# Two-layer hybrid transformer plus one gated layer: the first gate/up block of each feed-forward computed one token tile at a time

## The chip, the cores and the metric

The kernel runs on one core of a Trainium2 chip. The metric is the device time of one execution, in microseconds (us); lower is better. All 256 tokens of one sequence and all three layers are computed by this one core.

## The reference, cut to what matters

The input is `x`, 256 tokens of 1024 features. Two layers of a first kind are followed by one layer of a second kind. The two kinds differ in their attention; both end in a gated feed-forward, and that is where the change lies:

```python
# layers 0 and 1
h = layer_norm(ALPHA * x + heads @ w_o, ln1_g, ln1_b)
ffn = (silu(h @ w_gate) * (h @ w_up)) @ w_down        # 1024 -> 2816 -> 1024
x = layer_norm(ALPHA * h + ffn, ln2_g, ln2_b)

# layer 2
x = x + ga_m * rms_norm(y, g_post_mix)                 # y = heads @ w_out
h = rms_norm(x, g_pre_ffn) * (1 + sc_f) + sh_f
gate, up = split(h @ w_gate_up, 2)
x = x + ga_f * rms_norm((silu(gate) * up) @ w_down, g_post_ffn)
```

All arrays are float32.

## The kernel before, in words

**Tiles.** The 256 tokens are two tiles of 128 (`TT = 2`, `P = 128`, `S = 256`; `t` is the tile). Tokens lie on partitions in `x` and `z`. For a product over features they must lie along the free axis, so each tile is transposed on TensorE (`to_columns`, L924) into two PSUM banks of four 128-feature chunks each (`u` = 0, 1), and the result goes to `xh` and `xl`, 128 x 8 chunks x 256 tokens.

**Split precision.** A product of two float32 matrices is made of three matmuls in the type float32r. Each operand is the sum of a rounded upper part and a remainder: `xh` and `xl` for activations, `wh` and `wl` for weights. The three are `xh*wh`, `xl*wh` and `xh*wl`. ScalarE writes the upper parts (L1436 for weights, L1447 for the columns), VectorE the remainders (L1666 for weights, L1678 or, in layer 2, L1682 and L1684 for the columns). In layer 2 ScalarE first applies the modulation to the columns (L1451).

**Weights.** SyncE loads each megabyte of weights into one of three slots of `raw` (L855 for gate and up) as soon as VectorE has finished the remainder that used the slot before. `wh` and `wl` have three slots too (`NW`): ScalarE may write slot n once TensorE has finished block n-3.

**Feed-forward.** `ffn(L)` on TensorE has 22 blocks (`NGU`). A block holds 128 gate and 128 up features. Weights are stationary (128 x 128), the moving operand is `xh` or `xl` with 256 columns, both token tiles at once: 2 (gate, up) x 8 chunks x 3 = 48 matmuls (L1001 to L1003) into one PSUM bank, gate in columns 0 to 255 and up in 256 to 511. After the 48th, ScalarE takes the silu and VectorE the product. In layers 0 and 1 VectorE also multiplies rows of `w_ada` meanwhile (L1731), whose megabyte loads share SyncE's queue (L875), and some blocks are followed by eight matmul records of one column (L988). The down product is L960, with 512 moving columns.

**Order around the change.** The output projection of attention (`heads_part`, L1317, 512 moving columns) is finished for tile 0 first, then for tile 1. In tile 1's last part, after its first half, TensorE transposes tile 0 (`mid_columns(L, 0)`). When tile 1's second half has been issued, `mid_columns(L, 1)` makes TensorE wait for tile 1's norm and transposes it; then comes `ffn(L)`, whose first block waits (`columns_ready`) for the columns of both tiles. On VectorE, `to_gates` goes through the tiles in order: for tile 0 the residual and statistics (L1692, L1694), the norm (L1703, L1706) with the power on GpSimd between them (L2298), the remainder of the first gate/up weights, the column remainders; then the same norm and columns for tile 1, and only then the remainders of the second and third gate/up weights. In layer 2 the norm consists of L1903, L1906 and L1775, with sums of squares on ScalarE (L1595, L1600).

Every engine runs its own program in order. A counter `full` is raised by TensorE after each filled bank, in an order that is planned once and is the same for all engines.

Of the kernel before, what the change touches and what calls it, by code (L numbers as in the profile page):

```python
# [23 lines left out]
P, S, TT, D = 128, 256, 2, 1024  # L24
KC = D // P
# [590 lines left out]
def program(nc, A, out):  # L616
    with ExitStack() as ctx:
        def sb(name, shape, dt=F32):
            return ctx.enter_context(nc.sbuf_tensor(name, shape, dt))
# [4 lines left out]
        ps = ctx.enter_context(nc.psum_tensor("ps", [P, 8, 512], F32))  # L624
# [7 lines left out]
        xh = sb("xh", [P, KC, S], F32R)  # L632
        xl = sb("xl", [P, KC, S], F32R)
# [113 lines left out]
        def ev(*name):  # L747

            if name not in events:
                events[name] = sem("ev_" + "_".join(map(str, name)))  # L750
            return events[name]
# [4 lines left out]
        def wait_done(eng, key):  # L756
            eng.wait_ge(done[U.eng[key]], U.mine[key])
# [126 lines left out]
        def _(pe):  # L884
# [3 lines left out]
            def fill(ins, key):  # L888
                filled[0] += 1
                assert U.full[key] == filled[0], key  # L890
                ins.then_inc(full, 1)

            def claim(key):

                if U.prev[key] is not None:
                    wait_done(pe, U.prev[key])
                return U.bank[key]

            def parts(item):

                m = SPLIT[item]
                pe.wait_ge(wl_ready, m + 1)
                return wh[:, m % NW, :], wl[:, m % NW, :]

            def columns_ready(name, L, t, u):
                if U.eng[name, L, t, u] == "dve":
                    wait_done(pe, (name, L, t, u))
                else:
                    pe.wait_ge(cols_ready, COLS[name, L] + 2 * t + u + 1)

            def leave(ins, item):
                use[0] += 1
                assert USED[item] == use[0]
                ins.then_inc(used, 1)

            mm = nc.tensor.matmul

            def to_columns(name, L, src, t):

                for u in range(2):  # L920
                    key = (name, L, t, u)
                    b = claim(key)
                    for c in range(4):
                        ins = nc.tensor.transpose(ps[:, b, c * P:(c + 1) * P], src[:, t, (4 * u + c) * P:(4 * u + c + 1) * P], ident)  # L924
                    fill(ins, key)
# [57 lines left out]
            def ada(q):  # L983

                b = claim(("ada", q))
                pe.wait_ge(ada_summed, 2 * q + 2)
                for c in range(4):
                    ins = mm(ps[:, b, c:c + 1], adasum[:, q % NSUM, c * P:(c + 1) * P], ones[:, 0:1], start=True, stop=True)  # L988
                fill(ins, ("ada", q))

            def ffn(L):
                for i in range(NGU):
                    a, b = (w.rearrange("p (v k n) -> p v k n", v=2, k=KC) for w in parts(("gu", L, i)))
                    bank = claim(("gu", L, i))
                    for v in range(2):
                        o = ps[:, bank, v * S:(v + 1) * S]
                        for k in range(KC):
                            if i == 0 and v == 0 and k % 4 == 0:
                                columns_ready("hT", L, 0, k // 4)
                                columns_ready("hT", L, 1, k // 4)  # L1000
                            mm(o, a[:, v, k, :], xh[:, k, :], start=k == 0, stop=False)  # L1001
                            mm(o, a[:, v, k, :], xl[:, k, :], start=False, stop=False)  # L1002
                            ins = mm(o, b[:, v, k, :], xh[:, k, :], start=False, stop=k == KC - 1)  # L1003
                    fill(ins, ("gu", L, i))
                    if L < 2 and i in ADA_GU:
                        ada(ADA_Q[L][ADA_GU[i]])
                product_rows("dn", "d", L, gh, gl, FC, lambda t, k: pe.wait_ge(gated_ready, FC * L + k + 1),
                             lambda i: ada(ADA_Q[L][ADA_DN[i]]) if L < 2 and i in ADA_DN else None,
                             (lambda: next_columns(L + 1, 0)) if L < 2 else None)

            def next_columns(L, t):

                if L:
                    pe.wait_ge(ev("norm2" if L < 2 else "norm_in", L - 1), t + 1)
                else:
                    pe.wait_ge(s_x[t], 16)
                to_columns("xT", L, z if L == 2 else x, t)

            def mid_columns(L, t):

                pe.wait_ge(ev("norm1", L), t + 1)
                to_columns("hT", L, z if L == 2 else x, t)
# [137 lines left out]
            def gain_rows():  # L1160

                pe.wait_ge(ev("mod"), 1)
                for v in range(2):
                    for h in range(2):
                        b = claim(("G", v, h))
                        for c in range(4):
                            k = 4 * h + c
                            ins = mm(ps[:, b, c * P:(c + 1) * P], aff[:, 2 + v, k:k + 1].broadcast_to([P, P]), ident, start=True, stop=True)
                        fill(ins, ("G", v, h))
# [155 lines left out]
            def mixer(L):  # L1325

                for stage, *a in ORDER[L]:
                    if stage == "win":
                        win_part(L, *a)
                    elif stage == "second" and L:  # L1330
                        next_columns(L, 1)
                    elif stage == "gains":
                        gain_rows()
                    elif stage == "idxT":
                        turn_index(*a)
                    elif stage == "lg":
                        index_logits(*a)
                    elif stage == "ckvT":
                        turn_compressed()
                    elif stage == "kd":  # L1340
                        latent_head_keys()
                    elif stage == "vd":
                        latent_head_values()
                    elif stage == "nT":
                        turn(*a)
                    elif stage == "cmp1":
                        compress_hidden(*a)
                    elif stage == "cmp1T":
                        turn_hidden()
                    elif stage == "cmpS":  # L1350
                        compressed_scores()
                    elif stage == "cmpT":
                        turn_compressed_probs()
                    elif stage == "cmpV":
                        compressed_values()
                    elif stage == "cmp2":
                        compress_out()
                    elif stage == "vectors":
                        vectors()
                    elif stage == "c":  # L1360
                        turn_latents(L)
                    elif stage == "uq":
                        latent_queries(L)
                    elif stage == "ukv":
                        latent_keys(L)
                    elif stage == "ab":
                        turn_heads(L, *a)
                    elif stage == "ct":
                        turn_latent_heads(L, *a)
                    elif stage == "flip":  # L1370
                        flip_bias(*a)
                    elif stage == "S":
                        scores(L, *a)
                    elif stage == "T":
                        turn_probs(L, *a)
                    elif stage == "V":
                        values(L, *a)
                    elif stage == "ht":
                        turn_outputs(L, *a)
                    elif stage == "wo":  # L1380
                        k, t = a
                        ins = heads_part(L, (k,), t)
                        if (k, t) == (1, 1):
                            leave(ins, ("wo", L, 0))
                heads_part(L, (5,) if L < 2 else (4, 5), 0)
                heads_part(L, (6, 7), 0)
                for i in (1, 2):
                    leave(heads_part(L, (2 * i, 2 * i + 1), 1), ("wo", L, i))
                heads_part(L, (6, 7), 1)
                mid_columns(L, 1)  # L1390
                ffn(L)


# [972 lines left out]
```

## Time and profile before

| | us |
|---|---|
| median of three runs | 1138.37 (1136.17 to 1141.06) |
| the profiled execution, its own time | 1137.21 |
| its span in the profile | 1135.4 |
| TensorE matmul busy | 1036.1 (91%) |
| TensorE weight load busy (overlaps matmul) | 924.7 (81%) |
| VectorE busy | 683.4 (60%) |
| ScalarE busy | 444.3 (39%) |
| GpSimd busy | 48.1 (4%) |
| mean granted TensorE clock | 0.961 of full speed |

Matmul records overlap: the start of one matmul follows that of the one before by less than the duration of a record. What a matmul costs in a stream is the distance between starts, and the duration is a latency. Where the profile shows a group such as `x8`, its time reaches from the first start to the last end. A float32 matmul (not float32r) leaves two records, a transpose one.

### The profile page before, as it was taken

The numbers are of one execution on the slowest core, as the hardware profiler recorded it, in microseconds if no ns is written. First come the engines' busy times: TensorE is split into PE (matmuls) and PEld (weight loads), VectorE is DVE, ScalarE is ACT, GpSimd is POOL, SyncE is SP. The second block draws the span as 40 slices with busy tenths as digits, with TensorE's granted clock in tenths as the row PEclk, the third lists the DMA queues.
The fourth block names the chain that finished last, engine by engine and source line by source line (L and its number), as shares of the span: only waits on it lengthen the run. The fifth ranks groups of instructions, "written<-read, shape, count | busy, mean of one in ns | idle before, by whom it ended". The sixth has DMA issues, their size and how long they took to land.

```text
span 1135.4 us, 16076 instructions
## 1 busy us (share of the span) xinstructions
PE 1036.1 (91%) x6560; PEld 924.7 (81%) x6560; DVE 683.4 (60%) x1264; ACT 444.3 (39%) x683; POOL 48.1 (4%) x70
## 2 busy tenths in 40 slices
PE   6999869999999899977999999789979859999996
PEld 5877659999988888756999988687756649999985
DVE  2656566777755755456777764756764545555543
ACT  3445324333333355424333333354444344333331
POOL 5100010000000200001000000100000000000000
PEclk8999998999999999898999999989987989999998
DMA  8643029988754554115998865453410026666550
GB/s 268 219 144 111 1 74 270 286 261 259 279 172 133 171 176 142 45 38 172 277 279 252 279 225 164 148 176 123 132 54 1 1 74 171 181 180 181 184 181 38
DMA packets 191274, 185.09 MB, mean 163 GB/s; under 512 B 7082, under 2 KB 160837, under 8 KB 191200
## 3 DMA queue, kind: packets, MB, share of 16 engines
q1 hardware_dynamic: 188288, 175.85, 50.4%
q0 software_dynamic: 2768, 7.87, 2.4%
q8 instruction: 53, 0.87, 0.3%
q10 hardware_dynamic: 144, 0.33, 0.1%
q14 instruction: 21, 0.17, 0.0%
HBM read 182.97 MB, written 1.06 MB: 162 GB/s over the span
## 4 chain that ended last, share of the span: by engine, by line
PE 79%; DVE 12%; ACT 5%; issue 2%; POOL 1%; DMA 1%; SPq 0%; POOLq 0%; DVEq 0%; ACTq 0%
PE ps L960 14%; PE ps L1001 11%; PE ps L1002 11%; PE ps L1003 11%; PE ps L1317 5%; PE ps L938 5%; PE ps L940 4%; PE ps L939 4%; PE ps L1045 3%; DVE wl L1666 3%; PE ps L1055 2%; ACT wh L1436 1%; DVE probs L1883 1%; ACT probs L1460 1%; PE ps L1080 1%
## 5 line engine op out<-in xcount | busy, mean ns | idle before, releaser
L1666 DVE TENSOR_TENSOR wl<-raw,wh 128x2048 fp32r<-128x2048 f32 (+5 forms) x147 | 319.6, 2176 | 219.2 <-ACT wh L1436 219.0
L1436 ACT ACTIVATE wh<-raw 128x2048 fp32r<-128x2048 f32 (+5 forms) x147 | 268.2, 1824 | 443.1 <-PE ps L1003 247.1
L1001 PE MATMUL ps<-xh,wh 128*128 128x256 f32 x1056 | 302.9, 287 | 3.3 <-DVE xl L1684 2.0
L1002 PE MATMUL ps<-xl,wh 128*128 128x256 f32 x1056 | 301.8, 286 | 0.0
L1003 PE MATMUL ps<-xh,wl 128*128 128x256 f32 x1056 | 301.6, 286 | 0.0
L1001 PEld LDWEIGHTS ps<-xh,wh 128*128 128x128 f32 x1056 | 204.6, 194 | 4.4 <-issue 4.4
L1002 PEld LDWEIGHTS ps<-xl,wh 128*128 128x128 f32 x1056 | 204.7, 194 | 0.0
L1003 PEld LDWEIGHTS ps<-xh,wl 128*128 128x128 f32 x1056 | 204.5, 194 | 0.0
L938 PE MATMUL ps<-wh,xh 128*128 128x384 f32 (+5 forms) x288 | 108.2, 376 | 16.4 <-DVE xl L1678 6.4
L940 PE MATMUL ps<-wh,xl 128*128 128x384 f32 (+5 forms) x288 | 102.1, 354 | 0.0
L939 PE MATMUL ps<-wl,xh 128*128 128x384 f32 (+5 forms) x288 | 102.0, 354 | 0.0
L1460 ACT ACTIVATE probs<-probs,nmx 128x128 f32<-128x128 f32 (+1 forms) x128 | 57.2, 447 | 99.0 <-DVE nmx L1886 99.0
L960 PE MATMUL ps<-wh,gh 128*128 128x512 f32 x264 | 84.1, 392 | 1.7 <-DVE modv L1659 1.7
L960 PE MATMUL ps<-wl,gh 128*128 128x512 f32 x264 | 83.4, 390 | 0.0
L960 PE MATMUL ps<-wh,gl 128*128 128x512 f32 x264 | 83.3, 389 | 0.0
L938 PEld LDWEIGHTS ps<-wh,xh 128*128 128x128 f32 x288 | 56.7, 197 | 29.2 <-issue 17.6
L1045 PE MATMUL ps<-ut 64*128 64x128 f32 (+5 forms) x256 | 62.1, 366 | 3.2 <-DVE nmx L1886 3.2
L1731 DVE SCALAR_TENSOR_TENSOR adasum<-adaw,cact,adasum 128x512 f32<-128x512 f32 x84 | 62.7, 746 | 0.2
L939 PEld LDWEIGHTS ps<-wl,xh 128*128 128x128 f32 x288 | 56.8, 197 | 2.8 <-issue 0.2
L940 PEld LDWEIGHTS ps<-wh,xl 128*128 128x128 f32 x288 | 56.5, 196 | 2.9
L960 PEld LDWEIGHTS ps<-wh,gh 128*128 128x128 f32 x264 | 49.1, 188 | 11.8 <-DVE modv L1659 2.1
L2298 POOL TENSOR_TENSOR rs<-va,half 128x1 f32<-128x1 f32 (+2 forms) x19 | 21.7, 1140 | 868.6 <-DVE va L1698 465.6
(254 smaller groups left out, 1191.1 us busy)
## 6 DMA issues: line engine op xcount, KB each, us to landing
raw<-in_w_down SPq DMA_DIRECT2D x33, 1024.0 KB, 5.0
adaw<-in_w_ada SPq DMA_DIRECT2D x24, 1024.0 KB, 7.1
raw<-in_w_gate SPq DMA_DIRECT2D x44, 512.0 KB, 4.4
raw<-in_w_up SPq DMA_DIRECT2D x44, 512.0 KB, 5.8
raw<-in_w_gate_up SPq DMA_DIRECT2D x44, 512.0 KB, 5.2
raw<-in_w_in SPq DMA_DIRECT2D x12, 768.0 KB, 4.5
raw<-in_w_in SPq DMA_DIRECT2D x8, 1024.0 KB, 5.1
raw<-in_w_o SPq DMA_DIRECT2D x8, 1024.0 KB, 5.0
```

The lines of the kernel that those rows point to most:

```text
L938: mm(o, xh[:, 4 * h + k, xs], a[:, k, :], start=h == k == 0, stop=False)
L939: mm(o, xh[:, 4 * h + k, xs], b[:, k, :], start=False, stop=False)
L940: ins = mm(o, xl[:, 4 * h + k, xs], a[:, k, :], start=False, stop=h == 1 and k == 3)
L960: ins = mm(ps[:, 2 * t + h, :], x3[:, k, xs], w3[:, k % 2, h * 512:(h + 1) * 512], start=k == 0 and w3 is a and x3 is sh, stop=k == nk - 1 ...
L1001: mm(o, a[:, v, k, :], xh[:, k, :], start=k == 0, stop=False)
L1002: mm(o, a[:, v, k, :], xl[:, k, :], start=False, stop=False)
L1003: ins = mm(o, b[:, v, k, :], xh[:, k, :], start=False, stop=k == KC - 1)
L1045: ins = mm(ps[:, b, a:e], ut[qp:qp + kk, qs, t * P:(t + 1) * P], keys, start=True, stop=True)
L1436: me.go(activation(wh[:, m % NW, 0:n], raw[:, ITEM[item] % NRAW, 0:n], ACT.Copy), wh_ready)
L1460: ins = activation(probs[:, k % 4, a:e], probs[:, k % 4, a:e], ACT.Exp, bias=nmx[:, k % 4, t:t + 1], accum_out=sums[:, SUMS_AT[L][j.group] ...
L1666: me.go(V.tensor_tensor(wl[:, m % NW, 0:n], raw[:, ITEM[item] % NRAW, 0:n], wh[:, m % NW, 0:n].bitcast(F32), ALU.subtract), wl_ready)
L1731: me.go(V.scalar_tensor_tensor(out=o, in0=w, scalar=cact[:, k:k + 1], in1=o, op0=ALU.mult, op1=ALU.add), ada_summed if n == 3 else None)
```

## The change

On TensorE alone, the first of the 22 blocks of each layer is computed in two halves of 128 moving columns, tile 0 and then tile 1. `mid_columns(L, 1)` moves from before `ffn(L)` to between the halves. The two halves write the same PSUM bank, gate and up of each tile in their old places, and the bank is still handed over after the last matmul. Blocks 1 to 21, and the other engines' programs, are unchanged. It applies to all three layers.

```diff
                 for i in range(NGU):
                     a, b = (w.rearrange("p (v k n) -> p v k n", v=2, k=KC) for w in parts(("gu", L, i)))
                     bank = claim(("gu", L, i))
-                    for v in range(2):
-                        o = ps[:, bank, v * S:(v + 1) * S]
-                        for k in range(KC):
-                            if i == 0 and v == 0 and k % 4 == 0:
-                                columns_ready("hT", L, 0, k // 4)
-                                columns_ready("hT", L, 1, k // 4)
-                            mm(o, a[:, v, k, :], xh[:, k, :], start=k == 0, stop=False)
-                            mm(o, a[:, v, k, :], xl[:, k, :], start=False, stop=False)
-                            ins = mm(o, b[:, v, k, :], xh[:, k, :], start=False, stop=k == KC - 1)
+                    for t in range(TT) if i == 0 else (None,):
+                        if t:
+                            mid_columns(L, 1)
+                        n = S if t is None else P
+                        c = (t or 0) * P
+                        for v in range(2):
+                            o = ps[:, bank, v * S + c:v * S + c + n]
+                            for k in range(KC):
+                                if t is not None and v == 0 and k % 4 == 0:
+                                    columns_ready("hT", L, t, k // 4)
+                                mm(o, a[:, v, k, :], xh[:, k, c:c + n], start=k == 0, stop=False)
+                                mm(o, a[:, v, k, :], xl[:, k, c:c + n], start=False, stop=False)
+                                ins = mm(o, b[:, v, k, :], xh[:, k, c:c + n], start=False, stop=k == KC - 1)
                     fill(ins, ("gu", L, i))
@@
                 heads_part(L, (6, 7), 1)
-                mid_columns(L, 1)
                 ffn(L)
```

## Rows read from the trace of the kernel before

**Rows 1.** The page's chain that ended last: shares of the span by engine, by line.
```profile
PE 79%; DVE 12%; ACT 5%; issue 2%; POOL 1%; DMA 1%; SPq 0%; POOLq 0%; DVEq 0%; ACTq 0%
```

**Rows 2.** TensorE's waits: line, releaser: us in total, times, longest us.
```profile
PE ps L924 <- DVE x L1706: 12.4, 2, 6.2
```

**Rows 3.** Timeline of TensorE, layer 0: start us, us, engine, line, operation [idle before].
```profile
160.93 1.04 PE L924 MATMUL ps<-cst,x 128*128 128x128 f32 x8
162.96 0.39 PE L1317 MATMUL ps<-wh,xl 128*128 128x512 f32 x1
169.54 1.97 PE L924 MATMUL ps<-cst,x 128*128 128x128 f32 x8 [6.20 <-DVE x L1706]
172.16 0.55 PE L1001 MATMUL ps<-xh,wh 128*128 128x256 f32 x1 [0.65 <-DVE xl L1678]
...
180.23 0.28 PE L1001 MATMUL ps<-xh,wh 128*128 128x256 f32 x1
```

**Rows 4.** The same, layer 1 and then layer 2.
```profile
523.84 1.97 PE L924 MATMUL ps<-cst,x 128*128 128x128 f32 x8 [6.19 <-DVE x L1706]
...
534.82 0.28 PE L1001 MATMUL ps<-xh,wh 128*128 128x256 f32 x1
...
923.34 1.09 PE L924 MATMUL ps<-cst,z 128*128 128x128 f32 x8 [1.74 <-DVE z L1775]
...
934.34 1.97 PE L924 MATMUL ps<-cst,z 128*128 128x128 f32 x8 [8.52 <-DVE z L1775]
938.33 0.55 PE L1001 MATMUL ps<-xh,wh 128*128 128x256 f32 x1 [2.02 <-DVE xl L1684]
...
945.71 0.28 PE L1001 MATMUL ps<-xh,wh 128*128 128x256 f32 x1
```

**Rows 5.** Timeline of VectorE: column remainders, layer 0's two tiles and weights, then layer 2's tile 0.
```profile
162.20 1.29 DVE L1678 TENSOR_TENSOR xl<-ps,xh 128x512 fp32r<-128x512 f32 x2 [0.90 <-ACT xh L1447]
...
171.33 0.69 DVE L1678 TENSOR_TENSOR xl<-ps,xh 128x512 fp32r<-128x512 f32 x1 [1.84 <-ACT xh L1447]
...
172.79 4.49 DVE L1666 TENSOR_TENSOR wl<-raw,wh 128x2048 fp32r<-128x2048 f32 x2
...
926.03 0.69 DVE L1684 TENSOR_TENSOR xl<-scratch,xh 128x512 fp32r<-128x512 f32 x1
```

**Rows 6.** Timeline of TensorE, one matmul of 256 columns and the next.
```profile
172.51 0.41 PE L1002 MATMUL ps<-xl,wh 128*128 128x256 f32 x1
172.73 0.41 PE L1003 MATMUL ps<-xh,wl 128*128 128x256 f32 x1
...
192.83 0.28 PE L1001 MATMUL ps<-xh,wh 128*128 128x256 f32 x1
192.95 0.28 PE L1002 MATMUL ps<-xl,wh 128*128 128x256 f32 x1
```

**Rows 7.** Timeline of TensorE, shorter float32 matmuls, two records each.
```profile
109.80 0.39 PE L1077 MATMUL ps<-proj,pT 128*128 128x128 f32 x2
110.03 0.39 PE L1080 MATMUL ps<-proj,pT 128*128 128x128 f32 x2
...
123.99 0.33 PE L1077 MATMUL ps<-proj,pT 128*128 128x64 f32 x2
124.16 0.39 PE L1080 MATMUL ps<-proj,pT 128*128 128x64 f32 x2
```

**Rows 8.** Stretches: us; busy us of PE, PEld, DVE, ACT, POOL; PEclk, DMA share, GB/s.
```profile
150.00:152.00 2.00, 0.75 (x3) 0.66 (x4) 1.20 (x1) 0.00 (x0) 0.00 (x0) 1.00 0.00 0
...
167.00:168.00 1.00, 0.00 (x0) 0.00 (x0) 0.76 (x1) 0.00 (x0) 1.00 (x1) 0.51 0.00 0
...
177.00:178.00 1.00, 1.00 (x9) 1.00 (x9) 0.27 (x1) 0.00 (x0) 0.00 (x0) 0.87 1.10 321
...
376.00:380.00 4.00, 4.00 (x20) 3.86 (x18) 1.87 (x2) 0.27 (x1) 1.32 (x2) 0.67 0.75 213
```

**Rows 9.** Waits of ScalarE, 172 to 290 us, layer 0's feed-forward.
```profile
ACT wh L1436 <- PE ps L1003: 72.1, 19, 6.5
```

## The prediction

> **What bounds the kernel now.** I read the page's chain first: 79% of the span is TensorE's work and 12% VectorE's [rows 1]. So a change must either shorten TensorE's own stream or close a gap in it. Next I read TensorE's waits, where the reader sees the gaps by cause. At the top stands the transpose that waits for a tile's norm, L924 on L1706, twice, up to 6.2 us [rows 2]. The timeline shows where they lie: idle 6.20 us in layer 0, 6.19 in layer 1, 8.52 in layer 2 (there on L1775), each just ahead of the transposes of tile 1, and a second, smaller wait of 0.65, 0.65 (same form in layer 1) and 2.02 us between these and the first gate/up matmul [rows 3, 4]. These are the waits for tile 1's norm. Last the granted clock: it falls from 1.00 to 0.50 within the gap (2.4 to 1.2 GHz), at 167.0 us, 3.8 us after TensorE fell idle, and is back only at about 177.2 [rows 8]. Thus some 23 of the first block's 48 matmuls run at 0.22 us apiece instead of 0.12 [rows 6].
>
> In the feed-forward itself ScalarE, which starts each block's weights, waits for TensorE and for nothing else, 19 times in 118 us [rows 9]: TensorE sets the pace. Hence what the first block gains or loses reaches the end undiminished.
>
> **The change part by part.**
>
> *Removed from in front of the block: the wait for tile 1's norm.* Tile 0's columns are there early. In layer 0 TensorE has issued the last matmul of the projection at 162.96, which at 512 columns takes it to about 163.2. The two column remainders end at 162.89 and 163.49 (162.20 plus 0.69, and plus 1.29) [rows 3, 5], and by the other waits TensorE starts some 0.14 us after such an end (172.16, from the remainder that ended at 172.02). So tile 0's half can begin at 163.2. Its weight remainder comes before both in VectorE's program, so it is no later. In layer 2 the first remainder ends at 926.72 (926.03 plus 0.69) [rows 5], and the half begins at 926.86.
>
> *Added: 48 more matmuls.* 96 of 128 columns replace 48 of 256, each with a weight load of its own. Their price r is the number that decides, and the trace has no float32r matmul under 256 columns. From below: two float32 records with 64 columns and a full weight load take 0.17 us to the next start, 0.085 a record [rows 7]; a weight load can hardly come faster. From above: a true float32 matmul of 128 columns takes 0.23 us, for both its records [rows 7]; that is what r would be if the fast type lost its advantage on short operands. Between them: one float32 record of 128 columns takes 0.11, and so does a transpose of 128 (eight in 1.04 us, less the last one's latency of 0.27, over seven) [rows 3, 7]. A float32r matmul is one record too, with an equal 128 x 128 load of four-byte weights, and it streams at most as long. I take r = 0.11. A half then costs 48 x 0.11 = 5.3 us and both 10.6, against 48 x 0.12 = 5.8 for the undivided block at full clock [rows 6]: 4.8 us more work per layer.
>
> The Trainium skill ("TensorE: Matmul & The Clock Gate", sections "LDWEIGHTS" and "Back-to-back issue gap") speaks against splitting in the same way: a weight load takes its number of columns over 1.2 GHz, 107 ns here, twice the 53 ns in which 128 columns stream, so halving the moving columns does not halve the time. It also gives about 81 ns for a stream of load and matmul pairs of 128 columns, without naming float32r. By 107 ns a half would take an estimated 5.1 us, by 81 ns 3.9; no row here has such a matmul, so neither is tested.
>
> *Moved: tile 1's transposes, behind tile 0's half.* VectorE's and GpSimd's work on tile 1's norm does not wait for TensorE, so the norm ends when it did. The queues move as follows: on SyncE's and GpSimd's nothing is passed; ScalarE's third gate/up split and VectorE's second and third remainders stand behind tile 1's columns, and these come no later than before as long as tile 0's half ends before the norm.
>
> Layer 0: the half ends at 163.2 + 5.3 = 168.5, a second before 169.54, where the transposes start as before. TensorE has then been idle for 1.0 us instead of 6.2, so I take the clock as full. At full clock tile 0's transposes, from 160.93, gave a first remainder at 162.89; with 0.14 that is 2.10 us [rows 3, 5], where tile 1's took 2.62 at half clock (169.54 to 172.16) [rows 3]. This latency stays in the open: the other half is already spent. Tile 1's half starts at 169.54 + 2.10 = 171.64 and ends at 176.9. Before, block 1 started at 180.23 [rows 3]. Gain 3.3 us.
>
> Layer 1: 523.84 + 2.10 + 5.3 = 531.2 against 534.82 [rows 4]. Gain 3.6 us.
>
> Layer 2: the half runs 926.86 to 932.2 and the transposes still start at 934.34 [rows 4]. That leaves 2.1 us idle, 1 us of transposes, and another 2.5 us or so of waiting, since at full clock the columns are ready 3.52 us after the transposes start (923.34 to 926.86 for tile 0 [rows 4, 5]). If the clock stays full, tile 1's half starts at 937.86 and ends at 943.2, against 945.71: gain 2.5. If it falls, the start is 938.33 as before, some 16 matmuls run in 3.4 us at 0.21 each (the half-clock distance of [rows 6], and at half clock the transposes too are 0.21 apart), the other 32 in 3.5: end 945.2, gain 0.5. Rows speak both ways: a 2.2 us gap with little around it left the clock at 1.00 near 151 us, yet from 375 us on one of equal length was followed by 2.6 us at 0.50 (mean 0.67 over 376 to 380) [rows 8]. I take 1.3.
>
> *At no cost:* the two new semaphore waits per tile, hidden in waits that exist. The second block's weights: their remainder ended at about 175.1 before (VectorE took 4.49 us for two of them from 172.79 [rows 5]) and can only come earlier, while block 1 wants them at 176.9. Without that cover each microsecond late would be one lost. The megabyte loads come up to 3.6 us nearer to their use, but in this stretch ScalarE never waited for a load, always for TensorE, 3.8 us on average (72.1 over 19) [rows 9]; were that cover gone, a block would be late by what its load is.
>
> **Sum.** 3.3 + 3.6 + 1.3 = 8.2 us. The profiled execution took 1137.2 (span 1135.4 and 1.8 around it), giving 1129.0; it lies 1.2 below the median of 1138.4, so against that I forecast 1130.2.
>
> **The rivals.**
>
> *A: the short matmul is slow (the other side).* If a float32r matmul of 128 columns costs the 0.225 us of a float32 one, a half takes 10.8 us. Layer 0: 163.2 to 174.0, transposes, start at 176.1, end at 186.9 against 180.23, a loss of 6.7; layer 1, by the same count from 517.65 (523.84 less its idle 6.19), 541.3 against 534.82, a loss of 6.5; layer 2, 926.86 to 937.7, plus 3.5 for transposes and columns, plus 10.8, 952.0 against 945.71, a loss of 6.3. In all 19.5 slower: 1157.9. It decides from r of about 0.14: there the halves cost what idle and clock give back. For it: every float32r matmul here has 256 columns or more, so nothing vouches for the short ones. Against it: at 256 to 512 columns the distances follow one column per clock (0.12 and 0.23), with no sign of a second regime.
>
> *B: the gaps that remain still bring the half clock.* TensorE waits about 1.0 us, transposes, and waits 1.2 more in layers 0 and 1. If the clock falls there as well, each pays 16 matmuls at 0.10 more plus a slower transpose, about 2 us: gains 1.3, 1.6 and 0.5, or 3.4 in all, 1135.0. For it: the fall at 375 us followed a short gap [rows 8]. Against it: near 151 us a longer gap kept 1.00 [rows 8].
>
> *C: the fast end.* r = 0.085: halves of 4.1 us, each layer 1.2 better, full clock in layer 2: 8.2 + 3.6 + 1.2 = 13.0 faster, 1125.4. The 81 ns of the page named above would give about the same.
>
> **How the numbers follow.** The forecast (r from 0.10 to 0.12) has 45%, A 35%, B 12%, C 8%. The forecast's own range is 1127 to 1133. Less than 0.5% (5.7 us) cannot be told from no change. Faster by more: C, and nearly all of the forecast, 0.50; the low end of the forecast and B make 0.14 for the same; A makes 0.36 slower. As 35% lie at 1158, the range must reach there: 1125 to 1160.
>
> **What would show it.** In the changed profile: the distance between L1001 to L1003 starts at 128 columns (0.11, or 0.225 under A); TensorE idle ahead of tile 1's transposes of about 1.0, 1.0 and 2.1 us, none under A; the wait for the column remainders between the transposes and tile 1's half grown from 0.65 to about 1.2 us; the clock at 1.00 from 160 to 180 us; block 1 starting 3.3 us earlier relative to the end of the projection in layer 0. I am wrong if r is above 0.12, if the clock falls in layers 0 or 1, or if later blocks give back the lead by waiting for weights.

## The result, and the profile after

| | before | after |
|---|---|---|
| median, same chip | 1138.24 us (1136.17 to 1141.06, 6 runs) | 1154.09 us (1141.66 to 1158.19, 6 runs) |
| profiled execution, its own time | 1137.21 | 1153.91 |
| its span | 1135.4 | 1152.1 |
| TensorE matmul busy | 1036.1 | 1072.9 |
| mean granted clock | 0.961 | 0.950 |

The ratio is 1.0117 (95% interval 1.0091 to 1.0142): slower. The kernel was 15.9 us slower by the medians, and its runs spread over 16.5 us where the kernel before spreads over 5.

In the new file the gate/up matmuls are L1005 to L1007, the projection is L1321. First TensorE's waits (line, releaser: total us, times, longest), which answer to [rows 2]:

```profile
PE ps L924 <- DVE x L1709: 1.8, 2, 0.9
PE ps L924 <- DVE z L1778: 1.7, 1, 1.7
```

The waits for tile 1's norm are gone or short: two of 6.2 us became two of 0.9, and layer 2's 8.52 has no row (the 1.7 is tile 0's wait in layer 2, 1.74 before [rows 4]). So the change does what it says. Now the timeline of TensorE in layer 0, which answers to [rows 3]:

```profile
163.82 0.39 PE L1321 MATMUL ps<-wh,xl 128*128 128x512 f32 x1
...
164.22 0.27 PE L1007 MATMUL ps<-xh,wl 128*128 128x128 f32 x1
164.33 0.27 PE L1005 MATMUL ps<-xh,wh 128*128 128x128 f32 x1
...
170.40 1.09 PE L924 MATMUL ps<-cst,x 128*128 128x128 f32 x8 [0.88 <-DVE x L1709]
172.47 0.48 PE L1005 MATMUL ps<-xh,wh 128*128 128x128 f32 x1 [0.97 <-DVE xl L1681]
172.74 0.42 PE L1006 MATMUL ps<-xl,wh 128*128 128x128 f32 x1
172.96 0.41 PE L1007 MATMUL ps<-xh,wl 128*128 128x128 f32 x1
...
182.77 0.52 PE L1005 MATMUL ps<-xh,wh 128*128 128x256 f32 x1
...
186.01 0.28 PE L1005 MATMUL ps<-xh,wh 128*128 128x256 f32 x1
```

Tile 0's half has starts 0.11 us apart, as forecast. Tile 1's half begins 2.07 us after the transposes start (2.10 forecast). But its matmuls are 0.21 apart, all 48 of them: 10.3 us instead of 5.3. Block 1, 256 columns wide, starts at half clock too and reaches the 0.12 distance only near 186.0. The stretches of the same trace (columns as in [rows 8]), of layer 0, then layer 1, then layer 2:

```profile
170.00:172.00 2.00, 1.09 (x8) 0.85 (x8) 0.62 (x2) 0.91 (x2) 1.11 (x2) 1.00 0.09 12
172.00:174.00 2.00, 1.53 (x7) 1.54 (x8) 2.00 (x3) 1.97 (x2) 0.00 (x0) 0.56 0.90 229
...
182.00:184.00 2.00, 2.00 (x11) 2.00 (x11) 0.00 (x0) 0.99 (x1) 0.00 (x0) 0.50 1.10 344
186.00:188.00 2.00, 2.00 (x19) 2.00 (x18) 1.93 (x4) 0.60 (x2) 0.00 (x0) 1.00 0.27 65
...
529.00:531.00 2.00, 2.00 (x19) 2.00 (x18) 2.00 (x1) 0.86 (x1) 0.00 (x0) 0.91 0.93 338
531.00:533.00 2.00, 2.00 (x12) 2.00 (x11) 2.00 (x2) 0.00 (x0) 0.00 (x0) 0.50 0.31 86
...
940.00:942.00 2.00, 2.00 (x13) 2.00 (x12) 1.68 (x3) 1.19 (x1) 0.25 (x1) 0.56 0.00 0
958.00:960.00 2.00, 2.00 (x12) 2.00 (x11) 0.00 (x0) 0.00 (x0) 0.00 (x0) 0.50 1.19 298
```

The PEclk column is what to read. In layer 1 it falls within 529 to 531, in layer 2 at the start of 940 to 942, and both times the PE column says 2.00 of 2.00: TensorE was not idle, it was in the middle of a stream of 128-column matmuls, 2.3 and 1.9 us after its last idle stretch had ended (at 528.35 and 938.32). In layer 2 it is still 0.50 at 960, after two halves. The timeline of layer 2 (answers to [rows 4]):

```profile
938.32 0.30 PE L1005 MATMUL ps<-xh,wh 128*128 128x128 f32 x1 [1.04 <-DVE xl L1687]
...
946.85 1.93 PE L924 MATMUL ps<-cst,z 128*128 128x128 f32 x8
950.70 0.47 PE L1005 MATMUL ps<-xh,wh 128*128 128x128 f32 x1 [1.93 <-DVE xl L1687]
...
961.01 0.52 PE L1005 MATMUL ps<-xh,wh 128*128 128x256 f32 x1
...
964.24 0.28 PE L1005 MATMUL ps<-xh,wh 128*128 128x256 f32 x1
```

To find all 16.7 us between the two profiled executions I cut the span into stages. The gate/up stage runs from the last matmul of the projection to the first of the down product; the attention of layer 2 from the last down matmul of layer 1 to the last projection matmul of layer 2. In layer 2 these rows of the per-line view (minimum, median and maximum ns, then first and last start) of the trace after give 1083.4 - 936.9 = 146.5 us for the gate/up stage:

```profile
L1321 PE MATMUL ps<-wh,xl x32: 387/389/398, 908.3 to 936.9; 128*128 128x512 f32 x32
...
L960 PE MATMUL ps<-wh,gh x88: 388/389/403, 1083.4 to 1142.6; 128*128 128x512 f32 x88
```

Twelve traces, cut the same way (us; those of the delays stand with them below; a3 and a4 are further traces of the changed kernel, b1 and b2 of the kernel before):

| trace | own time | gate/up, layers 0, 1, 2 | attention of layer 2 |
|---|---|---|---|
| before | 1137.2 | 142.7 143.0 141.3 | 201.1 |
| b1 | 1136.9 | 143.2 143.1 141.2 | 201.2 |
| b2 | 1142.6 | 142.7 142.5 141.5 | 206.8 |
| after | 1153.9 | 145.9 144.3 146.5 | 209.0 |
| again | 1139.1 | 144.3 139.6 145.4 | 201.1 |
| a3 | 1155.1 | 145.9 144.3 146.5 | 208.9 |
| a4 | 1154.4 | 145.8 144.4 146.6 | 208.8 |
| late | 1174.1 | 155.6 155.5 153.1 | 201.8 |
| widelate | 1168.1 | 148.9 148.8 148.6 | 212.8 |
| warm256 | 1136.2 | 140.1 140.1 140.8 | 204.4 |
| warm128 | 1138.2 | 141.5 140.1 143.9 | 206.7 |
| fill2 | 1134.5 | 140.1 140.0 139.8 | 204.6 |

The down products differ by 0.1 us at most. Of the 16.7 us, 9.7 (3.2, 1.3, 5.2) are lost in the gate/up stages, where the change is, and 7.9 in the attention of layer 2, where no instruction changed; the rest gives 0.9 back. Both had to be explained.

### The profile page after: what moved, and what is told of

The parts are those of the page before. It is cut to its first block, busy times and chain, and to the rows that moved or that the text cites. A ratio compares the mean times of both kernels' runs of the same rounds, so it can differ in the third digit from the quotient of the medians.

```text
span 1152.1 us, 16358 instructions
## 1 busy us (share of the span) xinstructions
PE 1072.9 (93%) x6704; PEld 959.6 (83%) x6704; DVE 683.6 (59%) x1264; ACT 444.2 (39%) x683; POOL 48.0 (4%) x70
## 4 chain that ended last, share of the span: by engine, by line
PE 81%; DVE 11%; ACT 4%; issue 2%; POOL 1%; DMA 1%; SPq 0%; POOLq 0%; DVEq 0%; ACTq 0%
PE ps L960 14%; PE ps L1005 12%; PE ps L1007 11%; PE ps L1006 11%; PE ps L1321 5%; PE ps L938 5%; PE ps L940 4%; PE ps L939 4%; PE ps L1049 4%; DVE wl L1669 3%; PE ps L1059 2%; ACT wh L1439 1%; DVE probs L1886 1%; PE ps L1085 1%; PE ps L1084 1%
## 5 line engine op out<-in xcount | busy, mean ns | idle before, releaser
L1005 PE MATMUL ps<-xh,wh 128*128 128x256 f32 (+1 forms) x1104 | 322.5, 292 | 4.9 <-DVE xl L1687 3.0
L1006 PE MATMUL ps<-xl,wh 128*128 128x256 f32 (+1 forms) x1104 | 321.3, 291 | 0.0
L1007 PE MATMUL ps<-xh,wl 128*128 128x256 f32 (+1 forms) x1104 | 321.3, 291 | 0.0
L1005 PEld LDWEIGHTS ps<-xh,wh 128*128 128x128 f32 x1104 | 220.5, 200 | 6.4 <-DVE xl L1681 2.4
L1007 PEld LDWEIGHTS ps<-xh,wl 128*128 128x128 f32 x1104 | 220.6, 200 | 0.0
L1006 PEld LDWEIGHTS ps<-xl,wh 128*128 128x128 f32 x1104 | 220.5, 200 | 0.0
L1049 PE MATMUL ps<-ut 64*128 64x128 f32 (+5 forms) x256 | 65.6, 382 | 3.2 <-DVE nmx L1889 3.2
L960 PEld LDWEIGHTS ps<-wh,gl 128*128 128x128 f32 x264 | 49.6, 188 | 10.4
```

What stands on the lines that cost most here:

```text
L960: ins = mm(ps[:, 2 * t + h, :], x3[:, k, xs], w3[:, k % 2, h * 512:(h + 1) * 512], start=k == 0 and w3 is a and x3 is sh, stop=k == nk - 1 ...
L1005: mm(o, a[:, v, k, :], xh[:, k, c:c + n], start=k == 0, stop=False)
L1006: mm(o, a[:, v, k, :], xl[:, k, c:c + n], start=False, stop=False)
L1007: ins = mm(o, b[:, v, k, :], xh[:, k, c:c + n], start=False, stop=k == KC - 1)
L1049: ins = mm(ps[:, b, a:e], ut[qp:qp + kk, qs, t * P:(t + 1) * P], keys, start=True, stop=True)
```

## The experiments

**The changed kernel again (again, a3, a4).** No edit. The theories are named in the first text.

> The changed kernel once more, for its spread and a second trace. Two theories. SHORT: a stream of 128-column matmuls, each with its own 128 x 128 weight load, does not win back a TensorE clock that has fallen to 1.2 GHz and can lose it, so a half costs 48 x 0.213 = 10.2 us instead of 5.3, and block 1 starts at half clock too. GAPS: the clock falls because of the idle stretches around tile 1's transposes and comes back by itself some 4 to 5 us after TensorE is busy again, whatever the matmuls' width. SHORT expects, in each layer, half clock from its fall until about 3 us after block 1's first 256-column matmul, and a time 10 to 20 us above before; where the fall happens to come late in the second half, a layer loses little, so the runs spread. GAPS expects that this trace also shows recoveries inside the 128-column stream, and 0 to 5 us.

Measured 1154.1 us (1139.05 to 1155.93, 6 runs), ratio 1.0111 (1.0069 to 1.0153). The profiled execution was the fastest one, and it is the most telling trace. In its layer 0 the clock fell 2.7 us into the second half. In its layer 1 it stayed full through both halves. Its timeline and stretches there:

```profile
527.08 0.33 PE L1005 MATMUL ps<-xh,wh 128*128 128x128 f32 x1 [0.97 <-DVE xl L1681]
...
532.50 0.33 PE L1005 MATMUL ps<-xh,wh 128*128 128x256 f32 x1
...
528.00:530.00 2.00, 2.00 (x20) 2.00 (x20) 2.00 (x2) 0.59 (x1) 0.00 (x0) 1.00 0.94 324
530.00:532.00 2.00, 2.00 (x20) 2.00 (x20) 2.00 (x1) 0.00 (x0) 0.00 (x0) 1.00 0.35 109
```

The half takes 5.4 us, and the stage 139.6 us, 3.4 less than before. The forecast for layer 1 was a gain of 3.6. So the arithmetic of the forecast holds there, where the clock does. GAPS expected recoveries inside the stream; none is seen. SHORT's "about 3 us" at half clock in block 1 was 5.1 us in layer 0 and 4.0 in layer 2.

> The changed kernel, a third trace. Its first trace lost 9.7 us in the three gate/up stages (last projection matmul to first down matmul) and 7.9 us in layer 2's attention; the second lost 2.3 and 0. The kernel before also has traces with and without a loss in layer 2's attention (5.6 us in one of three). SHORT expects for this trace a gate/up loss between 2 and 20 us, made of half-clock stretches in the 128-column halves; in any layer where the clock stays full through them, a gain near 3.5 us. CHANCE (the attention loss is not the change's own) expects layer 2's attention at 201 to 209 us as in before; if the change makes it worse, it is above 206 here and in the next trace.

> The changed kernel, a fourth trace, same expectations as for the third: per layer either a gain near 3.5 us with full clock, or a loss up to about 8 us with half clock through the second half or both, and layer 2's attention anywhere in 201 to 209 us.

Measured 1155.12 and 1154.37 us. Both repeat the first trace to 0.1 us in each stage, attention of layer 2 included (208.9 and 208.8). Both lie above the 206 that was set as the mark against CHANCE.

**The halves without the overlap (late).** The transposes of tile 1 go back ahead of both halves.

```diff
-                        if t:
-                            mid_columns(L, 1)
@@
                 heads_part(L, (6, 7), 1)
+                mid_columns(L, 1)
                 ffn(L)
```

> Block 0 in halves as in the change, but tile 1's transposes stay ahead of both halves, as before. TensorE then enters the 96 short matmuls at half clock (it did so before, at 172.2 us). SHORT: all 96 at 0.213 = 20.5 us, and block 1's first 3 us at half clock (1.4 more): 22 against 8.1 before, 14 per layer, about 40 us slower in all, near 1178. GAPS: back at full after about 5 us as before, 23 x 0.213 + 73 x 0.112 = 13.1 against 8.1, 5 per layer, about 15 slower, near 1153.

Measured 1178.15 us (1173.8 to 1186.78, 4 runs), ratio 1.0368 (1.0322 to 1.0413). SHORT said 1178, GAPS 1153. Stretches and timeline of layer 0, where the 96 short matmuls run from 171.87 to 192.39 us:

```profile
172.00:182.00 10.00, 10.00 (x50) 10.00 (x48) 5.78 (x4) 2.40 (x2) 0.00 (x0) 0.50 0.76 239
182.00:192.00 10.00, 10.00 (x49) 10.00 (x48) 0.00 (x0) 0.00 (x0) 0.00 (x0) 0.50 0.62 182
...
192.39 0.52 PE L1003 MATMUL ps<-xh,wh 128*128 128x256 f32 x1
...
195.64 0.28 PE L1003 MATMUL ps<-xh,wh 128*128 128x256 f32 x1
```

20.5 us of unbroken work did not bring the clock back; 3.2 us of 256-column matmuls did. Layers 1 and 2 show the same: 20.5 us at half clock, then 2.8 and 2.5 us of block 1. GAPS falls.

**The same number of matmuls, wide (widelate).** The order of late, but the 96 matmuls stream 256 columns. The first 48 (`FILL` is 48 in every layer) are overwritten by block 0.

```diff
                     bank = claim(("gu", L, i))
+                    if i == 0:
+                        for n in range(FILL[L]):
+                            k = n % 8
+                            if n in (0, 4):
+                                columns_ready("hT", L, 0, n // 4)
+                                columns_ready("hT", L, 1, n // 4)
+                            mm(ps[:, bank, 0:256], a[:, 0, k, :], xh[:, k, 0:P].unsqueeze(1).broadcast_to([P, 2, P]), start=True, stop=True)
```

> The same order as the kernel late and the same 96 matmuls with 96 weight loads in front of block 1, but all stream 256 columns: first 48 with tile 0's 128 columns twice, whose result is overwritten, then block 0 undivided. Both enter at half clock. SHORT (the width of the stream decides): the clock comes back after about 5 us as before, 23 x 0.213 + 73 x 0.12 = 13.7 us against 8.1, 5.6 per layer, 17 slower than before, near 1155 and so over 20 us faster than late, although more columns are streamed. LOADS (a rival: so many matmuls with a weight load each, or the longer distance to block 1, keep the clock down): the same as late, 96 x 0.213, near 1178.

Measured 1159.89 us (1154.01 to 1168.05, 4 runs), ratio 1.0164 (1.013 to 1.0198): 18 us faster than late, with the same 96 weight loads and matmuls per layer and twice their columns streamed. Its stretches in layer 0:

```profile
172.00:177.00 5.00, 4.35 (x21) 3.98 (x20) 3.73 (x4) 2.99 (x3) 0.68 (x2) 0.50 0.53 210
177.00:182.00 5.00, 5.00 (x33) 5.00 (x32) 2.05 (x1) 0.00 (x0) 0.00 (x0) 0.71 0.84 229
182.00:187.00 5.00, 5.00 (x44) 5.00 (x43) 0.00 (x0) 0.00 (x0) 0.00 (x0) 1.00 1.10 343
```

The clock is back near 180. LOADS falls: with a weight load for each matmul in both kernels, the number of columns that it streams decides. The gate/up stages took 6.2, 5.8 and 7.3 us more than before (5.6 expected each). This trace is the slowest of its four runs, 30.9 us above that of before; nearly all the rest, 11.7 us, is its attention of layer 2 (212.8).

**Warming without halving (warm256, warm128).** Block 0 stays undivided. In the gap run 48 matmuls that are overwritten, with tile 0's columns twice (256) or once (128).

```diff
                     bank = claim(("gu", L, i))
+                    if i == 0:
+                        for n in range(FILL[L]):
+                            k = n % 8
+                            if n in (0, 4):
+                                columns_ready("hT", L, 0, n // 4)
+                            mm(ps[:, bank, 0:256], a[:, 0, k, :], xh[:, k, 0:P].unsqueeze(1).broadcast_to([P, 2, P]), start=True, stop=True)
+                        mid_columns(L, 1)
@@
                 heads_part(L, (6, 7), 1)
-                mid_columns(L, 1)
                 ffn(L)
```

In warm128 the matmul of that loop is this one:

```diff
+                            mm(ps[:, bank, 0:128], a[:, 0, k, :], xh[:, k, 0:P], start=True, stop=True)
```

> Block 0 undivided as before, but ahead of tile 1's transposes 48 extra matmuls whose result is overwritten: tile 0's 128 columns streamed twice, 256 columns each, 48 x 0.12 = 5.8 us of the gap. SHORT: the clock stays full into block 0: per layer 0.5 us (transposes) and 2.2 us (23 matmuls at 0.12 instead of 0.213) better in layers 0 and 1, up to 2 in layer 2; about 6 to 8 faster than before, near 1131. GAPS: the gaps around the transposes are those of the change (0.9 and 1.0 us), so the clock falls at or soon after block 0's start as it did there, and nothing or 1 us per layer is won: 1135 to 1139.

> As warm256, but the 48 extra matmuls stream tile 0's 128 columns once: 48 x 0.112 = 5.4 us. The same gaps and the same number of instructions. SHORT: the clock is lost as in the changed kernel (there at 172.2, 530.6 and 940.2 us), but block 0 is 256 wide and wins it back within 3 to 4 us, so each layer stands about where it stood before, 0 to 1 us better: 1135 to 1139, and clearly above warm256. GAPS: the same as warm256.

Measured 1135.3 us (ratio 0.9969, 0.9953 to 0.9985, 12 runs) for warm256 and 1138.98 (1.0, 0.9982 to 1.0018, 12 runs) for warm128. The first missed SHORT's forecast of 1131 by 4 us: it gained 2.7 us of the 6 to 8. In its trace the three stages fell by 2.6, 2.9 and 0.5 us, and layer 2's attention took 3.3 more. 1135.3 also lies in GAPS's range; what GAPS has against it is the difference between the two kernels, where it expected none. The second is where SHORT put it. The stretches behind tile 1's transposes, warm256 in layers 0 and 2:

```profile
174.00:176.00 2.00, 2.00 (x19) 2.00 (x19) 2.00 (x2) 0.80 (x1) 0.00 (x0) 1.00 0.97 330
...
939.00:941.00 2.00, 2.00 (x11) 2.00 (x11) 2.00 (x2) 0.25 (x1) 0.00 (x0) 0.50 0.04 8
```

and warm128 in layer 0, then in layer 2 (there the 44 last of the short extra matmuls, the transposes from 935.43, and what follows them):

```profile
174.00:176.00 2.00, 2.00 (x11) 2.00 (x11) 2.00 (x2) 0.37 (x1) 0.00 (x0) 0.50 0.86 332
...
929.00:937.00 8.00, 8.00 (x40) 7.96 (x39) 1.72 (x3) 1.61 (x4) 0.54 (x1) 0.50 0.00 0
...
935.43 1.93 PE L924 MATMUL ps<-cst,z 128*128 128x128 f32 x8
...
937.00:938.00 1.00, 0.36 (x2) 0.00 (x0) 0.00 (x0) 1.00 (x4) 0.00 (x0) 0.85 0.00 0
938.00:940.00 2.00, 0.62 (x5) 0.65 (x6) 1.61 (x4) 2.00 (x6) 0.00 (x0) 1.00 0.00 0
```

With wide extras layers 0 and 1 kept the clock and their stages fell by 2.6 and 2.9 us; with short ones layer 0 lost it and layer 1 did not. In layer 2, warm256 lost it after the 2.44 us in which TensorE waits for tile 1's columns. Two things limit the comparison. The idle is not quite the same: around the transposes of layer 0 it is 0.44 and 1.07 us in warm256, 0.86 and 1.07 in warm128. And in layer 2 of warm128 the clock came back at 937.3, after 44 short matmuls and the eight transposes, with no 256-column matmul in between. So short matmuls do not always keep the clock down; what makes the difference to late is open.

**Both gaps filled (fill2).** warm256 with 50 (layer 2: 60) extras ahead of the transposes, and `FILL2`, 8 (20), behind them.

```diff
                         mid_columns(L, 1)
+                        for n in range(FILL2[L]):
+                            mm(ps[:, bank, 0:256], a[:, 0, n % 8, :], xh[:, n % 8, 0:P].unsqueeze(1).broadcast_to([P, 2, P]), start=True, stop=True)
```

> warm256 with the rest of the gap filled too: 50 extra 256-column matmuls ahead of tile 1's transposes in layers 0 and 1 and 60 in layer 2, and 8 (layer 2: 20) more behind them, while TensorE waits for tile 1's columns. All results are overwritten. SHORT: layers 0 and 1 as warm256, whose clock did not fall there; in layer 2 warm256 ran block 0's first 3.4 us at half clock, which this saves, 1.5 us: 1 to 2 faster than warm256, 1133 to 1134. GAPS (the idle alone decides): the same here. If the extra matmuls run over into the time when the columns are ready, up to 0.3 us a layer is lost and it equals warm256.

Measured 1134.69 us (1129.91 to 1137.65, 9 runs), ratio 0.9955 (0.9937 to 0.9973): the lowest time here, below both the kernel before and the changed one. It is not clear of warm256 (0.9953 to 0.9985), and 1133 to 1134 was expected. Its layer 2, after the transposes:

```profile
937.00:939.00 2.00, 1.94 (x17) 1.83 (x16) 1.72 (x4) 2.00 (x2) 0.00 (x0) 1.00 0.00 0
```

Its three stages fell by 2.6, 3.0 and 1.5 us against the first trace: 7.1 us. 3.5 of these were lost again in layer 2's attention (204.6).

**The kernel before, twice more (b1, b2).**

> The kernel before, unchanged, for a second trace. If the half clock in layer 2's attention is a matter of chance, not of the change, this trace may show more or less than the 20.5 us between 760 and 900 us of the first; if the change causes what its own trace shows there (44 us), this one shows about 20 again. The gap ahead of the feed-forward: 10.2 us at half clock in layers 0 and 1, 13.7 in layer 2, as in the first.

> The same once more, a third trace, for the same question: about 20 us at half clock in layer 2's attention if the stretch is stable in the kernel before, up to 44 if it is chance.

Measured 1136.86 and 1142.57 us. The gate/up stages repeat to 0.5 us; the attention of layer 2 took 201.2 and 206.8. So that stretch can be slow without the change. b1 also shows the clock falling inside a stream of 512-column matmuls. Its timeline and stretches in layer 0, at the place of the 2.2 us gap in [rows 8] near 151 us:

```profile
151.77 0.50 PE L1317 MATMUL ps<-wh,xh 128*128 128x512 f32 x1 [2.20 <-DVE wl L1666]
...
152.00:153.00 1.00, 1.00 (x5) 0.81 (x5) 0.00 (x0) 0.00 (x0) 0.00 (x0) 1.00 0.12 37
153.00:154.00 1.00, 1.00 (x4) 0.77 (x3) 0.33 (x1) 0.00 (x0) 0.00 (x0) 0.53 0.80 221
```

It fell at 153.1, 1.3 us after the gap had ended, with TensorE busy all that time. So a fall within a busy stream is not by itself the stream's doing: idle before it can be part of it.

**A delay alone (delay15, delay28).** The kernel before with n = 15 or 28 extra matmuls in layer 1, overwritten at once, at the head of block 6 of the gate/up stage.

```diff
                     bank = claim(("gu", L, i))
+                    if (L, i) == (1, 6):
+                        for n in range(15):
+                            mm(ps[:, bank, 0:256], a[:, 0, n % 8, :], xh[:, n % 8, :], start=True, stop=True)
```

> The kernel before, with 15 extra 256-column matmuls (1.8 us, full clock, result overwritten) at the head of gate/up block 6 of layer 1; nothing else. They put the rest of layer 1 where the changed kernel has it, counted from the clock's last recovery (187.1 us of work left there to the last down matmul, 192.1 in before; a delay of 1.8 lands both alike relative to the moments at which the clock was seen to change). PHASE: what the changed kernel's three slow traces lose in layer 2's attention (208.9 against 201.1 us) comes from where in the clock's rhythm the layer boundary falls, and this kernel loses it too: about 1.8 + 7.8 slower than before, near 1147. CHANCE: attention is 201 in most runs and 207 in some, as in before; 1.8 slower, near 1140.

> As delay15, with 28 extra matmuls (3.4 us). PHASE: this longer delay brings the boundary back to the position of the kernel before, so it costs only its own 3.4 us and attention takes 201 us: near 1141.5, below delay15 although it computes more. CHANCE: 3.4 slower, near 1141.5, and above delay15.

Measured 1149.08 us (1146.03 to 1150.32, 4 runs), ratio 1.0099 (1.0076 to 1.0122), and 1142.4 us (1140.15 to 1144.72, 7 runs), ratio 1.0036 (1.0022 to 1.0051). The kernel before had 1138.03 beside them. The shorter delay costs 11.0 us, the longer one 4.4 (PHASE forecast 1147 and 1141.5, CHANCE 1140 and 1141.5). The same part of layer 2's attention in three traces, first the kernel before, then delay15, then delay28:

```profile
814.00:929.00 115.00, 95.74 (x493) 72.84 (x492) 61.22 (x221) 50.26 (x144) 1.63 (x3) 0.91 0.16 46
```
```profile
818.00:933.00 115.00, 99.77 (x483) 76.35 (x482) 58.01 (x210) 45.38 (x134) 1.08 (x2) 0.84 0.14 39
```
```profile
819.00:934.00 115.00, 95.94 (x494) 72.99 (x492) 61.20 (x220) 50.06 (x144) 1.62 (x3) 0.91 0.16 46
```

The mean clock is 0.91, 0.84, 0.91; the attention took 201.1, 206.3 and 201.2 us. PHASE fits and CHANCE does not: when the code reaches a stretch changes how much of it runs at half clock. As b2 lost 5.6 us there without any delay, this rests on the runs, whose ranges do not meet, more than on one trace of each. And delay15 lost 5.2 us there, not the 7.9 of the changed kernel. The attention there consists mostly of 128-column matmuls with waits between them (the x4 and x2 groups such as those of [rows 7]).

## Why the prediction was wrong

**The gap and its removal: right.** Waits for tile 1's norm of 0.9 us in layers 0 and 1 (1.0 forecast). In layer 2 there was none in the first trace, where the slow half covered it, and 1.92 us in the trace again, where the clock was full (2.1 forecast). The third sign of error, later blocks waiting for weights, did not come: behind block 0, TensorE has no wait in the gate/up stages of the changed kernel's trace.

**The price of the short matmul: right.** r is 0.11 to 0.113 us against 0.11. Rival A, which made it 0.225, is refuted, although its 1157.9 lies near the measured 1154.1. That this time lies within the stated 1125 to 1160 is luck: the range reached so far up only for A. The distance of 0.21 that the trace does show is that of half clock, the same for 128 and 256 columns. The Trainium skill ("TensorE: Matmul & The Clock Gate", section "LDWEIGHTS") gives a load as its columns over 1.2 GHz, an estimated 107 ns for 128. The distance between starts at full clock is within 6 ns of that; at half clock it is 213 ns. The 81 ns per load and matmul of its section "Back-to-back issue gap" are not reached here. Two sums of the prediction were off without bearing on the outcome. By its own terms the halves break even near r = 0.156, not 0.14. And 2.10 less the transposes' 1.04 leaves a wait of 1.1 us for the column remainders, not 1.2; measured were 0.97.

**The step that failed** is "so I take the clock as full". Its premise was that idle time decides over the clock, and idle time had shrunk. In layer 0 the clock fell at 172.2, after a stream of short matmuls, 0.88 us of idle and the transposes, within the 0.97 us of idle behind them; in layers 1 and 2 it fell inside the short stream itself. What brings the fall about stays open between the idle that is left and the short stream; no run has the change's gaps with a wide stream between them. For the short stream: wide extras kept the clock in layer 0 (warm256) and short ones did not (warm128), though with 0.4 us more idle. And in streams of 256 columns or more it never fell later than 1.4 us after an idle stretch of over 0.25 us, in any of the fourteen traces; where it fell inside a half, that was 1.9 to 2.7 us after one. For the idle: b1's fall in a wide stream.

The row that the prediction held against rival B, a gap near 151 us that kept 1.00, is not reliable. In three of the fourteen traces, two of them of the kernel before, the clock fell at the same 2.2 us gap or just behind it (b1 at 153.1, b2 at 152.3, a3 at 153.1 us).

**The second half of the same step** is the recovery. I priced a half-clock spell, in rival B and in layer 2, at 16 matmuls and 3.4 us. In the short halves there was no recovery in any trace of the changed kernel: in layer 0, 48 short matmuls at 0.10 more each (4.9 us), then block 1's first 3.2 us (1.5). Forecast gain 3.3, less 4.9 and 1.5, is a loss of 3.1; the stage lost 3.2. In layer 1 the half took 8.3 us, 3.0 too many, and block 1 ran 4.3 us at half clock (1.9): 3.6 less these is a loss of 1.3, as measured. In layer 2 the halves took 8.5 and 10.3 us instead of 5.3 each. Rival B named the half clock and priced it at about 2 us a layer, a third of layer 0's 6.4. Only if the clock survives, as in layer 1 of the trace again, does the forecast come out (3.4 against 3.6).

**"Reaches the end undiminished"** was wrong too. A shift ahead of a stretch whose clock comes and goes is not passed on unchanged: 1.8 us became 11.0. The 7.9 us in layer 2's attention are read as of this kind. That the changed kernel's own shift is what puts it in the bad position in three of four traces fits delay15, which copied that shift and lost 5.2 us, but was not shown by removing it from the changed kernel. That a trace of before (b2) also lost 5.6 there, with no shift, is open.

The same page of the Trainium skill ("Why this matters for your kernels") advises to keep TensorE continuously busy, without long gaps, to get and hold the full clock. The runs here show that this is not enough: in late it was busy 20.5 us on end at half clock.

## What to carry to other kernels

Splitting a 256-column float32r matmul into two of 128 nearly doubles its cost (0.12 us became 2 x 0.11). Such a stream did not win back a fallen clock in 20.5 us, so a lost clock before or in it costs far more than the idle time. To fill a gap, try wide work, even work that is thrown away: that gained 0.3 to 0.45% here where useful but short work lost 1.2%. And take several traces before crediting a stage: a shift of 2 us moved a far stage by 5.

## What the runs showed of the hardware that was not expected

- The granted clock fell from 2.4 to 1.2 GHz while TensorE was 100% busy with 128-column matmuls (529 to 531 us, 940 to 942 us after), 2.3 and 1.9 us after it had last been idle. It also fell in a busy 512-column stream, 1.3 us after a gap of 2.2 us (b1, 153.1 us).
- 96 float32r matmuls of 128 columns at 1.2 GHz, 20.5 us without a pause, did not restore 2.4 GHz in any of three layers; 256-column ones did after 3.2, 2.8 and 2.5 us (late). In warm128 it was restored at 937.3 us, after 44 of the short ones and eight transposes.
- At 1.2 GHz a float32r matmul takes 0.213 us from start to start with 128 or with 256 columns; at 2.4 GHz 0.11 to 0.113 and 0.12.
- A delay of 3.4 us cost 4.4, one of 1.8 us cost 11.0.
